# Chain steps over all four quadrants, one per attention unit, and another order for the last parts of y

## The chip, the cores and the metric

The kernel runs on one core of one Trainium2 chip. The metric is the device time of one execution in microseconds (us).

## The reference

Two decoder layers on 512 tokens of 1024 columns, then a last norm. In each layer one input projection feeds four head groups of 256 columns; their gated outputs stand side by side in y, and one output projection adds y to x.

```
def hybrid_layer(x, norm_w, w_in, w_out, ...):
    h = rmsnorm(x, norm_w)
    p_rwkv, p_conv, p_moba, p_ret = split(h @ w_in)
    y_rwkv = rwkv7_time_mix(p_rwkv) * silu(gate)   # state recurrence over time, then a norm with weight and bias, plus a bonus
    y_conv = short_conv_mix(p_conv) * silu(gate)   # B * conv_w3(C * h)
    y_moba = moba_attention(p_moba, rel_bias) * silu(gate)
    y_ret = retention_chunkwise(p_ret) * silu(gate)
    y = concatenate([y_rwkv, y_conv, y_moba, y_ret])
    return x + y @ w_out
```

The recurrence of RWKV (four heads of 64) is computed in eight chunks of 64 tokens: within a chunk by matrix products, from chunk to chunk by a chain, state(c+1) = w_end(c) * (GT(c) state(c)) + HP(c).

## The kernel before

y lies transposed in eight tiles of 128 rows: parts 0 and 1 are RWKV, 2 and 3 convolution, 4 and 5 attention, 6 and 7 retention. PE (TensorE) runs one long stream of fp32r matmuls of 128x512. A projection job (L770, L772, L773) has 24 of them, in four quarters of six: each product of fp32 quality is the sum of three, high by high, high by low, and low by high. The output product (L1233 to L1235) has eight weight tiles in each layer: out0 to out3 give the first 512 columns of the result, out4 to out7 the others, and each takes a pair of parts of y, in the order of `Y_ORDER`. In between stand blocks of small matmuls. An attention unit has scores (L1020), a turn (transposes, L1031) and values (L1047). RWKV has chunk_h (L1115, L1116), chunk_q (L1113), chunk_y1 (L1118, L1119), six chain steps (L1135) and chunk_y (L1148).

`layer_steps()` writes the order by hand: a slot is half a job, `mid[i]` stands between its two quarters, `after[i]` behind them. Every engine goes through this one list and does its own part of each step, in order. A step waits on semaphores for other engines.

Weights come by DMA from SP's one queue, in the order of use, into two buffers `w_raw`. ACT (ScalarE) makes the high part `w_hi` (L1307), POOL (GpSimd) the low part `w_lo` (L706), in two halves for each tile; only then may the next tile but one be loaded, and PE waits for the low part ahead of each output tile. DVE (VectorE) does most elementwise work. `split_y` makes the high part of one part of y on ACT (L1584) and the low part on DVE (L2035). Ahead of the weights of out4, SP loads x back into the rows that y used, row group by row group, and for this it waits for the low parts of y, two at a time:

```
if j == len(TILES) + 4:
    for n, t in enumerate(ROW_ORDER):
        sp.wait_ge(*at("y_split", layer, 2 * n + 2))
        load(x_rows[:, t, :], ..., f"x_back{t}")
```

So the weights of out4 to out7 lie behind the eighth `split_y` of the layer.

Of the kernel before, what the change touches and what calls it, by code (L numbers as in the profile page):

```python
# [36 lines left out]
N = 64  # L37
# [104 lines left out]
def layer_steps():  # L142

    s = [("k_pair",)]
    s += [("shift", "k0"), ("shift", "k1"), ("kk_input",), ("shift", "wa"), ("shift", "r0"), ("kk_square",),
          ("kk_norm",), ("kk_unit", 0), ("lora_tanh",), ("shift", "r1"), ("kk_unit", 1), ("lora",), ("shift", "v0"), ("decay_scan",), ("shift", "v1"),
          ("decay_exp",), ("factors", 0), ("gate", "rwkv", 0), ("factors", 1), ("gate", "rwkv", 1), ("factors", 2)]

    s += [("copy", "rq0"), ("copy", "rq1"), ("bonus",), ("rotate", "rq0"),
          ("copy", "rk0"), ("rotate", "rq1"), ("scores", 0), ("scores", 1), ("copy", "rk1"), ("rotate", "rk0"), ("to_rows", "v"), ("scores", 2),  # L150
          ("scores", 3), ("wide", 0, 0), ("wide", 0, 1), ("rotate", "rk1"), ("wide", 0, 2), ("wide", 0, 3),
          ("to_rows", "kap"), ("to_rows", "bet"), ("block_rows", 0), ("wide", 1, 0), ("wide", 1, 1), ("wide_out", 0), ("wide_out", 1),
          ("to_rows", "alp"), ("block_rows", 1), ("wide", 1, 2), ("wide", 1, 3), ("wide_out", 2), ("centre_v",), ("wide_out", 3), ("to_rows", "rk"),
          ("block_rows", 2)]

    last = [("gate", "ret", 0), ("gate", "ret", 1)] + [("copy", j) for j in ("mq0", "mk0", "mq1", "mk1")] + [("gate", "moba", 0), ("gate", "moba", 1)]
    last += [("conv_c", 0), ("conv_c", 1), ("conv_h", 0), ("conv_h", 1), ("conv_b", 0), ("conv_b", 1), ("gate", "conv", 0), ("gate", "conv", 1)]
    slots = 2 * len(last)  # L160
    mid, after = [[] for _ in range(slots)], [[] for _ in range(slots)]
    after[0] += [("retain_state",), ("retain_scores",)]
    after[1] += [("retain_sum",), ("inverse_eye",)]
    after[2] += [("retain_inner",), ("chunk_b",)]
    after[7] += [("ret_low",)]
    for i, step in [(INV0, ("inverse_x",)), (INV0, ("retain_past",)), (INV0, ("retain_out", 0)),
                    (INV0 + 1, ("inverse_y",)), (INV0 + 1, ("inverse_yt",)), (INV0 + 1, ("retain_out", 1)),
                    (INV0 + 2, ("corner_x",)), (INV0 + 3, ("corner_t",)), (9, ("ret_stat",)), (10, ("chunk_uw",)),
                    (11, ("chunk_gh",)), (17, ("chunk_y1",)), (21, ("ln_square",)), (22, ("ln_var",))]:
        mid[i].append(step)  # L170
    for c in range(1, NCH - 1):


        if c % 2:
            mid[12 + c].insert(0, ("chain", c))
    mid[13].append(("chunk_h",))
    after[9] += [("ret_root",), ("ret_recip", 0)]
    for u in range(UNITS + 1):


        if u > 0:
            mid[11 + 2 * u].append(("attend_turn", u - 1))
            after[11 + 2 * u].append(("attend_values", u - 1))
            if u % 3 == 0:
                after[11 + 2 * u].append(("attend_out", u // 3 - 1))
# [5 lines left out]
    mid[15][1:1] = [("chunk_q",), ("queries",)]  # L191
    after[19].append(("chunk_y",))
    for i, step in [(10, ("ret_recip", 1)), (11, ("ret_recip", 2)), (12, ("ret_recip", 3)), (13, ("ret_finish", 0)), (14, ("ret_finish", 1)),
                    (21, ("conv_taps", 0)), (24, ("conv_taps", 1)), (22, ("ln_recip", 0)), (23, ("ln_recip", 1)), (25, ("ln_recip", 2)), (26, ("ln_recip", 3)),
                    (26, ("ln_scale", 0)), (27, ("ln_scale", 1)), (28, ("rwkv_finish", 0))]:
# [22 lines left out]
    return step[1]  # L218


Y_ORDER = [6, 7, 4, 5, 0, 1, 2, 3]
ROW_ORDER = [3, 2, 0, 1]
STEPS = layer_steps()


def bank_jobs():
# [20 lines left out]
    for step in STEPS:  # L247
# [51 lines left out]
            layer += [("later0", 5, 1), ("later1", 6, 1)]  # L299
        elif kind == "chunk_q":  # L300
            layer += [("q0", 6, 1), ("q1", 5, 1)]
        elif kind == "chunk_y1":
            layer += [("y0", 5, 1), ("y1", 6, 2)]
        elif kind == "chain":
            layer.append((f"chain{step[1]}", 7, 1))
# [18 lines left out]
def trunk_kernel(nc, x, norm_w, w_in, w_out, rwkv_mu, rwkv_w0, rwkv_w2, rwkv_a0, rwkv_a2, rwkv_k_k,  # L324
# [25 lines left out]
    with ExitStack() as ctx:  # L350
# [91 lines left out]
        def s(name):  # L442
# [13 lines left out]
            "rotated": 4, "logit_max": 16, "prob": 16, "prob_norm": 16, "first_state": 1, "ln_sq": 2,  # L456
# [258 lines left out]
        def _(pe):  # L715
# [37 lines left out]
            for layer in range(DEPTH):  # L753
# [337 lines left out]
                def chunk_q():  # L1091
                    by_chunk("q", "q", range(NT))

                def chunk_y1():
                    by_chunk("y", "y", range(NT))

                def by_chunk(what, job, blocks):

                    U, W = UW[:, :, 0, :], UW[:, :, 1, :]
                    banks = [begin(f"{job}{c}", layer) for c in range(2)]  # L1100
                    for p in range(2):
                        for t in blocks:
                            for hh in range(2):
                                h = 2 * p + hh
                                m = t * HEADS + h
                                for c in range(2):
                                    r = slice(64 * c, 64 * c + 64)
                                    o = banks[c][head_rows(hh ^ c if what == "y" else hh), (p * NT + t) * CH:(p * NT + t + 1) * CH]
# [14 lines left out]
                def chain(c):  # L1123
# [3 lines left out]
                            pe.wait_ge(*read(j, layer))  # L1127
                        pe.wait_ge(*at("first_state", layer))
                    else:
                        pe.wait_ge(*read(f"chain{c - 1}", layer))  # L1130
                    b = begin(f"chain{c}", layer)
# [4 lines left out]
                    end(ins, f"chain{c}", layer)  # L1136

                def chunk_y():
                    pe.wait_ge(*read(f"chain{NCH - 2}", layer))
# [492 lines left out]
        def _(dve):  # L1632
# [57 lines left out]
            for layer in range(DEPTH):  # L1690
# [50 lines left out]
                def factors(part):  # L1741
# [29 lines left out]
                        placed(AR[:, 0], chunks(KN), flat[:, :, 0:CH], "alpha")  # L1771
                    else:
                        placed(AR[:, 1], chunks(R), flat[:, :, 1:CH + 1], "rho")
                        mark(dve.tensor_copy(w_end[:].rearrange("p a c -> p (a c)").unsqueeze(2), flat[:, :, CH:CH + 1]))
# [144 lines left out]
                def chunk_gh():  # L1919
# [8 lines left out]
                    dve.tensor_copy(ST[:, :, 1, :], HP[:, :, 0, :]).then_inc(s("first_state"), 1)  # L1928

                def chunk_h():  # L1930
                    decayed("later", slice(1, NT))
# [9 lines left out]
                        ins.then_inc(done(f"q{c}", layer), 1)  # L1941

                def chain(c):
                    dve.wait_ge(*full(f"chain{c}", layer))
# [3 lines left out]
                    b = ps(f"chain{c}", layer)  # L1948
                    for p in range(2):
                        ins = stt(ST[:, p, c + 1, :], b[:, p * N:(p + 1) * N], w_end[:, p, c:c + 1], HP[:, p, c, :], ALU.mult, ALU.add)  # L1950
                    ins.then_inc(done(f"chain{c}", layer), 1)

                def chunk_y():
                    dve.wait_ge(*full("y1", layer))
# [201 lines left out]
```

## Time and profile before

| | |
|---|---|
| time, median of 3 runs | 575.93 us (575.54 to 576.25) |
| profiled execution, its own time | 576.12 us |
| its span, first to last instruction | 574.3 us |
| PE busy | 565.8 us, 99% of the span |
| DVE, ACT, POOL busy | 379.9, 277.8, 249.5 us |
| mean granted clock of PE | 0.998 |

The span is what the rows below show; 1.8 us of the execution's time lie around it. A busy PE is not a PE at its peak: in the profile matmuls overlap, so the start of one row to the start of the next is what counts. PE, PEld (weight load), DVE, ACT and POOL are engines, SP is the queue of DMAs, and L12 is line 12 of the kernel.

### The profile page before, as it was taken

How to read it: one execution, taken by the hardware profiler on the slowest of the kernel's cores; microseconds unless marked ns; L12 is line 12 of the kernel's file. 1: busy time of each engine (PE TensorE's matmuls, PEld its weight loads, DVE VectorE, ACT ScalarE, POOL GpSimd, SP SyncE). 2: the span in 40 equal slices, each digit the busy share in tenths (PEclk: the TensorE clock that was granted, in tenths of full speed). 3: DMA queues.
4: the chain of work that ended last, by engine and by line, in shares of the span. 5: the costliest groups of instructions: out<-in, count | busy, mean ns of one | idle time of the engine just before them, and what ended most of it. 6: DMA issues, size and time to landing. Idle time of an engine off the chain costs nothing. (4 is left out here: it accounts for less than half of the span.)

```text
span 574.3 us, 12717 instructions
## 1 busy us (share of the span) xinstructions
PE 565.8 (99%) x5230; PEld 461.7 (80%) x5230; DVE 379.9 (66%) x644; ACT 277.8 (48%) x555; POOL 249.5 (43%) x197
## 2 busy tenths in 40 slices
PE   8999999999999999999999999999999999999995
PEld 6978888888877777888898788888888777788884
DVE  4989986482488557774444897947436865778173
ACT  6486241343574474534657643324357335735253
POOL 4937552044941322536335455402386313145340
PEclk9999999999999999999999999999999999999999
DMA  9546634056432122354544433332743321224513
GB/s 281 160 125 204 218 99 111 9 130 149 107 81 75 39 75 72 100 180 130 162 123 134 111 78 107 89 69 59 163 128 80 79 71 39 73 75 147 181 43 143
DMA packets 103374, 64.58 MB, mean 112 GB/s; under 512 B 29152, under 2 KB 94228, under 8 KB 103317
## 3 DMA queue, kind: packets, MB, share of 16 engines
q1 hardware_dynamic: 103316, 63.77, 39.9%
q8 instruction: 42, 0.69, 0.5%
q14 instruction: 16, 0.12, 0.1%
HBM read 55.61 MB, written 8.14 MB: 111 GB/s over the span
## 5 line engine op out<-in xcount | busy, mean ns | idle before, releaser
L706 POOL TENSOR_TENSOR w_lo<-w_raw,w_hi 128x512 fp32r<-128x512 f32 x156 | 216.7, 1408 | 282.2 <-ACT w_hi L1307 280.7
L770 PE MATMUL bank<-act_hi,w_hi 128*128 128x512 f32 x432 | 173.2, 401 | 0.0
L773 PE MATMUL bank<-act_lo,w_hi 128*128 128x512 f32 x432 | 168.5, 390 | 0.0
L772 PE MATMUL bank<-act_hi,w_lo 128*128 128x512 f32 x416 | 162.3, 390 | 0.0
L1307 ACT ACTIVATE w_hi<-w_raw 128x512 fp32r<-128x512 f32 x140 | 80.2, 621 | 78.3 <-PE bank L869 28.2
L770 PEld LDWEIGHTS bank<-act_hi,w_hi 128*128 128x128 f32 x432 | 81.1, 188 | 24.8 <-issue 8.4
L773 PEld LDWEIGHTS bank<-act_lo,w_hi 128*128 128x128 f32 x432 | 81.1, 188 | 17.4
L772 PEld LDWEIGHTS bank<-act_hi,w_lo 128*128 128x128 f32 x416 | 78.2, 188 | 14.9
L1233 PE MATMUL bank<-w_hi,act_hi 128*128 128x512 f32 x128 | 50.0, 391 | 0.0
L1235 PE MATMUL bank<-w_hi,act_lo 128*128 128x512 f32 x128 | 49.8, 389 | 0.0
L1234 PE MATMUL bank<-w_lo,act_hi 128*128 128x512 f32 x128 | 49.8, 389 | 0.0
L2040 DVE TENSOR_TENSOR x_or_y<-x_or_y,bank 128x512 f32<-128x512 f32 x16 | 11.0, 688 | 37.1 <-PE bank L1235 37.1
L1235 PEld LDWEIGHTS bank<-w_hi,act_lo 128*128 128x128 f32 x128 | 24.0, 188 | 5.0
L1234 PEld LDWEIGHTS bank<-w_lo,act_hi 128*128 128x128 f32 x128 | 24.0, 188 | 4.9
L1233 PEld LDWEIGHTS bank<-w_hi,act_hi 128*128 128x128 f32 x128 | 24.0, 188 | 4.9
L1476 ACT ACTIVATE pages<-pages,small 128x128 f32<-128x128 f32 (+3 forms) x32 | 17.9, 559 | 19.0 <-DVE small L1861 19.0
L867 PE MATMUL bank<-w_hi,act_hi 128*128 128x512 f32 x64 | 25.5, 398 | 0.0
L869 PE MATMUL bank<-w_hi,act_lo 128*128 128x512 f32 x64 | 25.0, 390 | 0.0
L868 PE MATMUL bank<-w_lo,act_hi 128*128 128x512 f32 x64 | 24.9, 390 | 0.0
L1482 ACT ACTIVATE pages<-bank 128x384 f32<-128x384 f32 (+1 forms) x24 | 11.3, 527 | 26.4 <-PE bank L1031 26.3
L1381 ACT ACTIVATE x_or_y<-bank 128x512 f32<-128x512 f32 x16 | 9.6, 598 | 30.0 <-PE bank L773 30.0
L1415 ACT ACTIVATE pages<-bank 128x512 f32<-128x512 f32 x16 | 9.6, 599 | 27.7 <-PE bank L773 27.7
(223 smaller groups left out, 946.2 us busy)
## 6 DMA issues: line engine op xcount, KB each, us to landing
w_raw<-in_w_in_dram SPq DMA_DIRECT2D x62, 512.0 KB, 4.0
w_raw<-in_w_out_dram SPq DMA_DIRECT2D x16, 512.0 KB, 3.8
pages<-in_x_dram SPq DMA_DIRECT2D x4, 512.0 KB, 6.2
x_or_y<-in_x_dram SPq DMA_DIRECT2D x4, 512.0 KB, 3.9
x_scratch<-x_or_y SPq DMA_DIRECT2D x4, 512.0 KB, 3.1
x_or_y<-x_scratch SPq DMA_DIRECT2D x4, 512.0 KB, 3.7
out_dram<-pages SPq DMA_DIRECT2D x8, 256.0 KB, 2.2
bias_scratch<-pages SPq DMA_DIRECT2D x1, 1280.0 KB, 7.5
```

The source lines that it names most:

```text
L706: ins = pool.tensor_tensor(low, raw, w_hi[:, i % HI, k, 0:n].bitcast(F32), ALU.subtract)
L770: mm(b[:, :], hi, act_hi[:, k, :], start=n == 0, stop=False)
L772: mm(b[:, :], lo, act_hi[:, k, :], start=False, stop=False)
L773: ins = mm(b[:, :], hi, act_lo[:, k, :], start=False, stop=n == KT - 1)
L867: mm(o, act_hi[:, n, tc], w_hi[:, :, n, :], start=n == 0, stop=False)
L868: mm(o, act_hi[:, n, tc], w_lo[:, :, n, :], start=False, stop=False)
L869: ins = mm(o, act_lo[:, n, tc], w_hi[:, :, n, :], start=False, stop=n == KT - 1)
L1233: mm(b[:, :], act_hi[:, k, tc], hi[:, wc], start=first, stop=False)
L1234: mm(b[:, :], act_hi[:, k, tc], lo[:, wc], start=False, stop=False)
L1235: ins = mm(b[:, :], act_lo[:, k, tc], hi[:, wc], start=False, stop=last)
L1307: go(w_hi[:, i % HI, k, 0:n], w_raw[:, i % RAW, k, 0:n], ACT.Copy).then_inc(s("w_high"), 1)
L1476: go(pb, pb, ACT.Exp, bias=row_max[:, n:n + 1], accum_out=row_sum[:, n:n + 1]).then_inc(s("prob"), 1)
```

## The change

A chain step's four products of 64x64 go to two banks: pair p = 0 to bank 7 as before, pair p = 1 to the projection bank that is not in use, with its two heads' rows exchanged, so that the step uses all four 64x64 quadrants of the array and not the two on the diagonal. DVE finishes a step with three operations for two. The six chain steps spread over the six attention units, one ahead of each unit's scores. Turns and values come one slot later; chunk_h, chunk_q and the halves of chunk_y1 stand behind the chain or the scores; chunk_y goes behind the last values. `Y_ORDER` puts convolution's parts (2, 3) ahead of RWKV's (0, 1); and scale and affine of RWKV's norm (`ln_scale`), and `rwkv_finish`, move to the end of the layer.

```diff
@@ layer_steps
-                    (11, ("chunk_gh",)), (17, ("chunk_y1",)), (21, ("ln_square",)), (22, ("ln_var",))]:
+                    (11, ("chunk_gh",)), (25, ("ln_square",))]:
...
-            mid[11 + 2 * u].append(("attend_turn", u - 1))
-            after[11 + 2 * u].append(("attend_values", u - 1))
+            mid[12 + 2 * u].append(("attend_turn", u - 1))
+            after[12 + 2 * u].append(("attend_values", u - 1))
...
-        if u in (1, 2, 3):
-            after[11 + 2 * u].append(("chain", 2 * u))
         if u < UNITS:
-            (after[11 + 2 * u] if u else mid[10]).append(("attend_scores", u))
-            (mid[12 + 2 * u] if u else after[11]).append(("attend_norm", u))
...
+            after[12 + 2 * u].append(("chain", u + 1))
+            (after[12 + 2 * u] if u else mid[10]).append(("attend_scores", u))
+            (mid[13 + 2 * u] if u else after[11]).append(("attend_norm", u))
+    after[12].append(("chunk_h",))
+    after[14].append(("chunk_q",))
...
+    after[16].append(("chunk_y1", 0))
+    after[18].append(("chunk_y1", 1))
+    after[24].append(("chunk_y",))
+    after[26].append(("ln_var",))
...
-    s += [("split_y", k) for k in Y_ORDER[:4]] + [("rwkv_finish", 1), ("split_y", 0), last[-1], ("conv_out", 0), ("split_y", 1), ("conv_out", 1)]
+    s += [("split_y", k) for k in Y_ORDER[:4]] + [("ln_scale", 0), ("ln_scale", 1), last[-1], ("conv_out", 0), ("conv_out", 1), ("split_y", 2), ("split_y", 3), ("rwkv_finish", 0), ("rwkv_finish", 1)]
...
-Y_ORDER = [6, 7, 4, 5, 0, 1, 2, 3]
-ROW_ORDER = [3, 2, 0, 1]
+Y_ORDER = [6, 7, 4, 5, 2, 3, 0, 1]
+ROW_ORDER = [3, 2, 1, 0]
@@ PE, chain
-                            r = slice(64 * hh, 64 * hh + 64)
-                            ins = mm(b[r, p * N:(p + 1) * N], GT[r, p, c, :], ST[r, p, c, :], start=True, stop=True)
+                            r = head_rows(hh)
+                            ins = mm(banks[p][head_rows(hh ^ p), 0:N], GT[r, p, c, :], ST[r, p, c, :], start=True, stop=True)
@@ DVE, chain
-                    for p in range(2):
-                        ins = stt(ST[:, p, c + 1, :], b[:, p * N:(p + 1) * N], w_end[:, p, c:c + 1], HP[:, p, c, :], ALU.mult, ALU.add)
+                    stt(ST[:, 0, c + 1, :], b[0][:, 0:N], w_end[:, 0, c:c + 1], HP[:, 0, c, :], ALU.mult, ALU.add).then_inc(done(f"chain{c}_0", layer), 1)
+                    for hh in range(2):
+                        o = head_rows(1 - hh)
+                        ins = stt(ST[head_rows(hh), 1, c + 1, :], b[1][o, 0:N], w_end[o, 1, c:c + 1], HP[o, 1, c, :], ALU.mult, ALU.add)
```

What an engine's order of instructions becomes is shown at three places; x4 means four alike in a row. The first is PE around chunk_q. Before, one block holds a chain step (L1135), chunk_q (L1113) and a turn (L1031) between two projection quarters (L770 to L773):

```order
L773 MATMUL bank<-act_lo,w_hi 128x512
L1135 MATMUL bank<-pages 64x64 x4
L1113 MATMUL bank<-pages 64x64 x32
L1031 MATMUL bank<-constants,pages 128x128 x6
L770 MATMUL bank<-act_hi,w_hi 128x512
L772 MATMUL bank<-act_hi,w_lo 128x512
L773 MATMUL bank<-act_lo,w_hi 128x512
```

In the changed kernel (line numbers of PE ahead of the chain's are smaller by one) the block that holds chunk_q (L1112) opens with values (L1046) and has chain and scores (L1019) ahead of it:

```order
L772 MATMUL bank<-act_lo,w_hi 128x512
L1046 MATMUL bank<-pages 64x128 x6
L1135 MATMUL bank<-pages 64x64 x4
L1019 MATMUL bank<-pages 64x384 x4
L1112 MATMUL bank<-pages 64x64 x32
L769 MATMUL bank<-act_hi,w_hi 128x512
L771 MATMUL bank<-act_hi,w_lo 128x512
```

The chain step moved in between values and scores, chunk_q behind the scores, and the turn stands by itself in a later quarter.

The second is ACT around the last attention unit: exponentials (L1476), the square roots of the norm's variance (`ln_var`, L1567, with a table load), the copies of the turned tile (L1482) for which PE's values wait, high parts of weights (L1307) and an affine step of convolution (L1491). Before:

```order
L1491 ACTIVATE pages<-pages,params 128x512
L1476 ACTIVATE pages,small<-pages,small 128x512 x2
L1567 ACT_TABLE_LOAD
L1567 ACTIVATE pages<-bank,units 128x512 x2
L1482 ACTIVATE pages<-bank 128x512 x2
L1307 ACTIVATE w_hi<-w_raw 128x512 x2
```

In the changed kernel these lines are L1477, L1483, L1308 and L1492, and L1521 copies RWKV's finished y (chunk_y):

```order
L1477 ACTIVATE pages,small<-pages,small 128x512 x2
L1308 ACTIVATE w_hi<-w_raw 128x512 x2
L1492 ACTIVATE pages<-pages,params 128x512
L1483 ACTIVATE pages<-bank 128x512 x2
L1521 ACTIVATE pages<-bank 128x8x64
L1521 ACTIVATE pages<-bank 64x8x64
```

`ln_var` is gone from the place between the exponentials and the copies, and the weights and the affine step of the next job stand there now.

The third is DVE at the end of a layer: the low parts of y (L2035), `rwkv_finish` (L2030 with the L1879 behind it), the gate of the last job (L1789), and `conv_out` (the other L1879). Before:

```order
L2035 TENSOR_TENSOR act_lo<-x_or_y,act_hi 128x512 x4
L2030 TENSOR_TENSOR pages<-pages 128x512
L1879 SCALAR_TENSOR_TENSOR x_or_y<-pages,x_or_y 128x512
L2035 TENSOR_TENSOR act_lo<-x_or_y,act_hi 128x512
L1789 SCALAR_TENSOR_TENSOR x_or_y<-x_or_y,bank 128x512
L1879 SCALAR_TENSOR_TENSOR x_or_y<-pages,x_or_y 128x512
L2035 TENSOR_TENSOR act_lo<-x_or_y,act_hi 128x512
L1879 SCALAR_TENSOR_TENSOR x_or_y<-pages,x_or_y 128x512
L2035 TENSOR_TENSOR act_lo<-x_or_y,act_hi 128x512 x2
```

In the changed kernel the low parts are L2043, `ln_scale` is L2034, the gate L1792, `rwkv_finish` L2038 and the product with the gate L1882:

```order
L2043 TENSOR_TENSOR act_lo<-x_or_y,act_hi 128x512 x4
L2034 TENSOR_TENSOR pages<-pages 128x512 x2
L1792 SCALAR_TENSOR_TENSOR x_or_y<-x_or_y,bank 128x512
L1882 SCALAR_TENSOR_TENSOR x_or_y<-pages,x_or_y 128x512 x2
L2043 TENSOR_TENSOR act_lo<-x_or_y,act_hi 128x512 x2
L2038 TENSOR_TENSOR pages<-pages 128x512
L1882 SCALAR_TENSOR_TENSOR x_or_y<-pages,x_or_y 128x512
L2038 TENSOR_TENSOR pages<-pages 128x512
L1882 SCALAR_TENSOR_TENSOR x_or_y<-pages,x_or_y 128x512
L2043 TENSOR_TENSOR act_lo<-x_or_y,act_hi 128x512 x2
```

`ln_scale` and both `rwkv_finish` now stand among the last instructions ahead of the eighth low part, which comes behind everything else.

## Rows read from the trace of the kernel before

**Rows 1.** The page: busy time by engine, and the clock in 40 slices.
```profile
PE 565.8 (99%) x5230; PEld 461.7 (80%) x5230; DVE 379.9 (66%) x644; ACT 277.8 (48%) x555; POOL 249.5 (43%) x197
...
PEclk9999999999999999999999999999999999999999
```

**Rows 2.** Waits of PE: line, awaited; us in total, times, longest.
```profile
PE bank L1047 <- ACT pages L1482: 0.3, 2, 0.2
```

**Rows 3.** Timeline of PE, chain 1 and chunk_h: start, us, instruction.
```profile
171.38 0.45 PE L1135 MATMUL bank<-pages 64*64 64x64 f32 x8
171.67 0.33 PE L1115 MATMUL bank<-pages 64*64 64x64 f32 x6
```

**Rows 4.** Timeline of PE, the block with chain 3, chunk_q and a turn.
```profile
181.33 0.39 PE L773 MATMUL bank<-act_lo,w_hi 128*128 128x512 f32 x1
181.65 0.38 PE L1135 MATMUL bank<-pages 64*64 64x64 f32 x5
...
181.93 1.10 PE L1113 MATMUL bank<-pages 64*64 64x64 f32 x62
182.96 0.87 PE L1031 MATMUL bank<-constants,pages 128*128 128x128 f32 x6
183.59 0.47 PE L770 MATMUL bank<-act_hi,w_hi 128*128 128x512 f32 x1
```

**Rows 5.** Timeline of PE, a turn that stands alone.
```profile
202.58 0.82 PE L1031 MATMUL bank<-constants,pages 128*128 128x128 f32 x6
203.16 0.48 PE L770 MATMUL bank<-act_hi,w_hi 128*128 128x512 f32 x1
```

**Rows 6.** Timeline of ACT, copies of the last unit's turned tile.
```profile
221.79 1.09 ACT L1482 ACTIVATE pages<-bank 128x512 f32<-128x512 f32 x2
```

**Rows 7.** Timeline of PE: layer 0, start of out0; out7's first use.
```profile
246.23 0.39 PE L1233 MATMUL bank<-w_hi,act_hi 128*128 128x512 f32 x1
...
276.15 0.39 PE L1233 MATMUL bank<-w_hi,act_hi 128*128 128x512 f32 x1
```

**Rows 8.** Timeline of DVE, end of layer 0.
```profile
243.18 3.82 DVE L2035 TENSOR_TENSOR act_lo<-x_or_y,act_hi 128x512 fp32r<-128x512 f32 x4 [0.87 <-ACT act_hi L1584]
246.93 0.68 DVE L2030 TENSOR_TENSOR pages<-pages 128x512 f32<-128x512 f32 x1
...
248.25 1.78 DVE L2035 TENSOR_TENSOR act_lo<-x_or_y,act_hi 128x512 fp32r<-128x512 f32 x1
...
250.55 1.18 DVE L1879 SCALAR_TENSOR_TENSOR x_or_y<-pages,x_or_y 128x512 f32<-128x512 f32 x1
...
253.69 0.69 DVE L2035 TENSOR_TENSOR act_lo<-x_or_y,act_hi 128x512 fp32r<-128x512 f32 x1 [0.15 <-ACT act_hi L1584]
```

**Rows 9.** Timeline of ACT: norm's affine, last gate, out7's high part.
```profile
236.87 0.82 ACT L1553 ACTIVATE pages<-pages,params 128x512 f32<-128x512 f32 x1
...
246.43 0.60 ACT L1381 ACTIVATE x_or_y<-bank 128x512 f32<-128x512 f32 x1 [1.20 <-PE bank L773]
...
270.36 1.15 ACT L1307 ACTIVATE w_hi<-w_raw 128x512 fp32r<-128x512 f32 x2 [1.64 <-DMA w_raw<-in_w_out_dram]
```

**Rows 10.** Timeline of POOL: low parts of out3, out4/5, out6/7.
```profile
247.69 3.50 POOL L706 TENSOR_TENSOR w_lo<-w_raw,w_hi 128x512 fp32r<-128x512 f32 x2 [2.44 <-ACT w_hi L1307]
261.06 5.02 POOL L706 TENSOR_TENSOR w_lo<-w_raw,w_hi 128x512 fp32r<-128x512 f32 x4 [9.88 <-ACT w_hi L1307]
268.34 6.41 POOL L706 TENSOR_TENSOR w_lo<-w_raw,w_hi 128x512 fp32r<-128x512 f32 x4 [2.26 <-ACT w_hi L1307]
```

**Rows 11.** Timeline of SP's queue: x back (L526), weights of out4 to out7.
```profile
245.83 8.91 SPq L526 DMA_DIRECT2D x_or_y<-in_x_dram  x4
254.79 11.69 SPq L548 DMA_DIRECT2D w_raw<-in_w_out_dram  x4
```

**Rows 12.** Timeline of POOL, layer 1: low parts of out6 and out7.
```profile
547.04 6.40 POOL L706 TENSOR_TENSOR w_lo<-w_raw,w_hi 128x512 fp32r<-128x512 f32 x4 [2.03 <-ACT w_hi L1307]
```

**Rows 13.** Timeline of PE, layer 1: first use of out7.
```profile
554.59 0.39 PE L1233 MATMUL bank<-w_hi,act_hi 128*128 128x512 f32 x1
```

More of the change, by code:

```diff
@@ L181, in layer_steps @@
         if u > 0:
-            mid[11 + 2 * u].append(("attend_turn", u - 1))
-            after[11 + 2 * u].append(("attend_values", u - 1))
+            mid[12 + 2 * u].append(("attend_turn", u - 1))
+            after[12 + 2 * u].append(("attend_values", u - 1))
             if u % 3 == 0:
-                after[11 + 2 * u].append(("attend_out", u // 3 - 1))
-        if u in (1, 2, 3):
-            after[11 + 2 * u].append(("chain", 2 * u))
+                after[12 + 2 * u].append(("attend_out", u // 3 - 1))
         if u < UNITS:
-            (after[11 + 2 * u] if u else mid[10]).append(("attend_scores", u))
-            (mid[12 + 2 * u] if u else after[11]).append(("attend_norm", u))
[L191 to L195, printed above, removed]
+            after[12 + 2 * u].append(("chain", u + 1))
[3 more added lines that the diff above has]
+    after[14].append(("chunk_q",))
+    mid[15].append(("queries",))
+    after[16].append(("chunk_y1", 0))
+    after[18].append(("chunk_y1", 1))
+    after[24].append(("chunk_y",))
+    after[26].append(("ln_var",))
+    for i, step in [(10, ("ret_recip", 1)), (11, ("ret_recip", 2)), (12, ("ret_recip", 3)), (13, ("ret_finish", 0)), (15, ("ret_finish", 1)),
+                    (21, ("conv_taps", 0)), (24, ("conv_taps", 1)), (26, ("ln_recip", 0)), (26, ("ln_recip", 1)), (27, ("ln_recip", 2)), (28, ("ln_recip", 3)),
+                    ]:
         after[i].append(step)
@@ L301, in bank_jobs @@
             layer += [("q0", 6, 1), ("q1", 5, 1)]
-        elif kind == "chunk_y1":
+        elif kind == "chunk_y1" and step[1] == 0:
             layer += [("y0", 5, 1), ("y1", 6, 2)]
         elif kind == "chain":
-            layer.append((f"chain{step[1]}", 7, 1))
+            layer += [(f"chain{step[1]}_0", 7, 1), (f"chain{step[1]}_1", 1 - place_of[projections[-1]], 1)]
         elif kind == "retain_scores":
@@ L1092, in chunk_q, with chunk_y1, by_chunk @@
                     by_chunk("q", "q", range(NT))
-                def chunk_y1():
-                    by_chunk("y", "y", range(NT))
-                def by_chunk(what, job, blocks):
+                def chunk_y1(p):
+                    by_chunk("y", "y", range(NT), (p,))
+                def by_chunk(what, job, blocks, pairs=(0, 1)):
                     U, W = UW[:, :, 0, :], UW[:, :, 1, :]
-                    banks = [begin(f"{job}{c}", layer) for c in range(2)]
-                    for p in range(2):
+                    banks = [begin(f"{job}{c}", layer) if 0 in pairs else ps(f"{job}{c}", layer) for c in range(2)]
+                    for p in pairs:
                         for t in blocks:
@@ L1107, in by_chunk @@
                                     r = slice(64 * c, 64 * c + 64)
[L1108 removed]
+                                    o = banks[c][head_rows(hh ^ {"y": c, "h": p}.get(what, 0)), (p * NT + t) * CH:(p * NT + t + 1) * CH]
                                     bet, kap, v = (rows[x][r, t, h * N:(h + 1) * N] for x in ("bet", "kap", "v"))
@@ L1129, in chain @@
                     else:
-                        pe.wait_ge(*read(f"chain{c - 1}", layer))
-                    b = begin(f"chain{c}", layer)
+                        for p in range(2):
+                            pe.wait_ge(*read(f"chain{c - 1}_{p}", layer))
+                    banks = [begin(f"chain{c}_{p}", layer) for p in range(2)]
                     for p in range(2):
                         for hh in range(2):
-                            r = slice(64 * hh, 64 * hh + 64)
-                            ins = mm(b[r, p * N:(p + 1) * N], GT[r, p, c, :], ST[r, p, c, :], start=True, stop=True)
-                    end(ins, f"chain{c}", layer)
+                            r = head_rows(hh)
+                            ins = mm(banks[p][head_rows(hh ^ p), 0:N], GT[r, p, c, :], ST[r, p, c, :], start=True, stop=True)
+                        end(ins, f"chain{c}_{p}", layer)
                 def chunk_y():
-                    pe.wait_ge(*read(f"chain{NCH - 2}", layer))
+                    for p in range(2):
+                        pe.wait_ge(*read(f"chain{NCH - 2}_{p}", layer))
                     for c in range(2):
@@ L1927, in chunk_gh @@
                         dve.wait_ge(*read(f"h{c}", layer))
-                    dve.tensor_copy(ST[:, :, 1, :], HP[:, :, 0, :]).then_inc(s("first_state"), 1)
+                    dve.tensor_copy(ST[:, 0, 1, :], HP[:, 0, 0, :]).then_inc(s("first_state"), 1)
+                    for hh in range(2):
+                        dve.tensor_copy(ST[head_rows(hh), 1, 1, :], HP[head_rows(1 - hh), 1, 0, :]).then_inc(s("first_state"), 1)
                 def chunk_h():
@@ L1943, in chain @@
                 def chain(c):
-                    dve.wait_ge(*full(f"chain{c}", layer))
+                    for p in range(2):
+                        dve.wait_ge(*full(f"chain{c}_{p}", layer))
                     if c == 2:
@@ L1947, in chain @@
                             dve.wait_ge(*read(f"later{x}", layer))
-                    b = ps(f"chain{c}", layer)
-                    for p in range(2):
-                        ins = stt(ST[:, p, c + 1, :], b[:, p * N:(p + 1) * N], w_end[:, p, c:c + 1], HP[:, p, c, :], ALU.mult, ALU.add)
-                    ins.then_inc(done(f"chain{c}", layer), 1)
+                    b = [ps(f"chain{c}_{p}", layer) for p in range(2)]
+                    stt(ST[:, 0, c + 1, :], b[0][:, 0:N], w_end[:, 0, c:c + 1], HP[:, 0, c, :], ALU.mult, ALU.add).then_inc(done(f"chain{c}_0", layer), 1)
+                    for hh in range(2):
+                        o = head_rows(1 - hh)
+                        ins = stt(ST[head_rows(hh), 1, c + 1, :], b[1][o, 0:N], w_end[o, 1, c:c + 1], HP[o, 1, c, :], ALU.mult, ALU.add)
+                    ins.then_inc(done(f"chain{c}_1", layer), 1)
                 def chunk_y():
```

12 lines of the change are left out of this document (5 added, 7 removed).

## The prediction

> **What bounds the kernel.** I read the page first: PE is busy 99% of the span and its granted clock stands in the top tenth in all 40 slices [rows 1], which is the level of 2.4 GHz. So the time is the length of PE's stream, and two things can change it: how much PE does, and whether something it waits for comes late. The list of waits, read next, shows that around the attention units PE waits for only one thing, the copies of the turned tile, for 0.3 us in all, in two places [rows 2]. Third, the timeline of PE shows what each small block costs; a quarter's matmuls begin 0.227 us apart, which is the unit below. Last, since the change reorders the end of the layer, I followed the weights of out4 to out7 back through POOL, ACT and SP's queue to DVE there [rows 7 to 11].
>
> All sums are made against the profiled execution, 576.12 us (span 574.3), and carried over to the median, 575.93.
>
> **The chain step.** Chain 1 begins at 171.38 and the next kind of matmul at 171.67: 0.29 us for eight passes of 64x64 [rows 3]. They lie on the two diagonal quadrants, four deep. Chunk_q uses all four quadrants, and there 62 such passes take from 181.93 to 182.96, 0.0166 us each [rows 4]; eight at this rate are 0.13. The most a step can save is thus 0.15, the least nothing. The start of the first pass does not halve, so I take 0.12, near the upper end because chunk_q has the same shape and type. Twelve steps: -1.4 us (0 to -1.8). DVE's third operation in each step costs PE nothing as long as the state is wanted only at the next chain step, a slot or more behind; without that cover a step would cost at most a pass of 128x512, 0.69 [rows 8], and this one has half of its rows and an eighth of its columns.
>
> The second bank is the projection bank that is not in use. Its former job has ended two quarters (2.7 us, 12 times 0.227) ahead of the chain, and the gate that reads such a bank takes 0.60 on ACT [rows 9] and 0.7 on DVE, so I charge no wait; if a reader came late, chain and scores behind it would stand on PE.
>
> **The regrouping.** The last projection matmul ahead of the block with chain 3 begins at 181.33 and the block at 181.65: 0.32 in place of 0.227, so going into a block of 64 rows costs 0.09. The turn at its end takes 0.63, from 182.96 to 183.59 [rows 4]; one that stands alone takes 0.58 [rows 5]. Two such blocks, opened by chain 3 and chain 5, vanish as blocks: chain steps go in between values and scores, chunk_q and the halves of chunk_y1 behind scores, turns stand alone. Each saves 0.09 of entry, 0.05 of the turn, and about 0.06 of the chain's first pass, which in the middle of a block lies over its neighbours (an estimate: a quadrant's pass in chunk_q, 4 x 0.0166). That is 0.2, twice in a layer; turn 0, which leaves the block of chunk_h, costs 0.05 more. I take -0.35 a layer, -0.7 in all (0 to -0.9). The other small matmuls are the same as before, only elsewhere.
>
> **Waits at units 4 and 5.** The 0.3 us of [rows 2] go, since ACT's passes for the norm (L1561, L1562) no longer stand ahead of unit 4's copies; in their place ACT now does a pair of weight passes (1.15, as in the last of [rows 9]) and a pass for convolution between unit 5's exponentials and the copies, which take 1.09 [rows 6]. Before, the table load and the square roots stood there. The values of unit 5 come a slot after its scores as before, and by these passes the copies end some 0.1 to 0.5 us a layer too late. I charge 0.2 a layer against the 0.15 that goes (0 to 0.5).
>
> PE's gain is thus 1.4 + 0.7 = 2.1, less 0.1 for these waits: **-2.0 us** (-0.6 to -2.7).
>
> **The end of the layer.** Here something comes later. In layer 0 out0 begins at 246.23 [rows 7]. Before, the last low part of y ends at 253.69 + 0.69 = 254.38 [rows 8]. SP's queue stands still at the loads of x until then, and at 254.79 the loads of out4 to out7 begin [rows 11]. POOL has the low parts of out4 and out5 by 261.06 + 5.02 = 266.08, and of out7 by 268.34 + 6.41 = 274.75 [rows 10]. PE takes out7 up at 276.15 [rows 7]: 1.40 us to spare. In layer 1 it is 547.04 + 6.40 = 553.44 [rows 12] against 554.59 [rows 13]: 1.15. These margins are all the cover there is.
>
> In the changed order DVE is free of the first four low parts at 243.18 + 3.82 = 247.00, and the next operation begins 0.07 ahead of that end [rows 8], so a pass of 0.68 counts 0.61. Two ln_scale: 248.2. On ACT each affine pass takes 0.82 and the last gate 0.60 [rows 9], and the gate now stands behind both: first affine to 248.5, second to 249.3, gate to 249.9. DVE's gate product cannot begin ahead of that and ends at 250.5. Ten operations follow (two conv_out, two low parts, four of rwkv_finish, two low parts): 6.1, and 0.15 of waiting for ACT as in [rows 8], 256.8. Before, POOL's low part of out3 ran at 247.69 for 3.50 us, and two DVE passes that read and write SBUF alone took 1.78 and 1.18 in that time and not 0.68 [rows 8, 10]: 1.6 more. That low part needs out3's high part, which ACT makes behind the gate; it now runs from about 250.5, again over such passes. So 258.4, 4.0 later than 254.38. Without any collision it is 2.4, with half as much again 4.8.
>
> The Trainium skill says the same of that collision, and limits it: in "SBUF — State Buffer", section "Who interferes with whom", the port pair that VectorE and GpSimd share is taken whole for one instruction, and the other one waits to its end. By that rule two POOL passes cost DVE at most twice a POOL pass, some 2.5 us as an estimate from that page's rule and the 1.26 of a POOL pass, in place of my 1.6, and the eighth low part would come at 259.3. The trace agrees with the rule as far as it goes: the two slow passes (1.78 and 1.18) lie inside POOL's two.
>
> Everything in SP's queue then slips by 4.0. The low part of out4 was ready at about 263.6 (half of the four passes) and is now at 267.6; out4 is wanted 96 matmuls behind out0, at 246.23 + 21.76 = 267.99. Just in time. Out5's comes at 266.08 + 4.0 = 270.1, and only then is out7's load issued. Before, the high part of out7 began 270.36 - 266.08 = 4.3 later [rows 9, 10], so now at about 274.4. POOL begins out6 at 272.3 and needs 1.6 for each half while DVE works on the residual: 275.5, where PE wants it six matmuls ahead of out7, at 274.79. Out7's halves follow at 1.26 each: 278.0 against 276.15. PE stands for 1.85 us in layer 0, and with 0.25 less margin for 2.1 in layer 1: **+3.9 us**. With 2.4 in place of 4.0 the same steps give 0.3 to 0.7 a layer, with 4.8 about 2.8: +0.6 to +5.7 in all. The first products of RWKV's parts are not late: out3 begins 72 matmuls behind out0, at 262.6, and the parts are ready at 258.4. What stands behind the end of layer 0 (the turn of the next layer's tiles) and of layer 1 (the stores) follows PE, so nothing gives the time back.
>
> Sum: -2.0 + 3.9 = +1.9, or **577.8 us**.
>
> **The rivals.** (a) The weights stay hidden: faster. The place is the eighth low part of y. If it ends no more than about 1.2 us later than before, at 255.6 or earlier, out7 is still ready and only PE's gain is left: 575.93 - 2.0 = 573.9. For it speaks that the loads of out4 and out5 now meet fewer loads of x, which go out earlier in pairs; against it, that eleven passes behind the gate alone bring 2.4.
> (b) A part of the stall: DVE collides little, or out7's load lands faster, and PE stands for some 1 us in each layer: -2.0 + 2.0, 575.9, no change.
> (c) The chain gives nothing, and the stall comes: 577.8 + 1.4 = 579.2. The place is the chain's banks: in each of them both heads, which lie on different row halves of the array, still write. A rule of the Trainium skill speaks for it: "TensorEngine Tiling (Array Packing)", section "Gotcha 1: PSUM Pressure", has it that row tiles which differ cannot use one PSUM bank at the same time, by which two matmuls of a bank would go one after the other, before and after. Against it: with one bank the eight passes took 0.29 [rows 3], 0.036 each, while in chunk_q a quadrant is given a pass every 4 x 0.0166 = 0.066 us [rows 4], about twice 0.036; so two ran side by side in that one bank.
>
> **Chances.** Likeliest case 0.5, (a) 0.2, (b) 0.2, (c) 0.1. The prediction is the likeliest case's 577.8, whose own range is 576.9 to 579.6. What a measurement here can tell from no change is 0.2%, or 1.15 us: faster is below 574.8, slower above 577.1. Slower then has (c) and nearly all of the likeliest case, 0.57; faster has (a) and a little of (b), 0.22; the rest, 0.21, is the same. The range that leaves out half of (a) and the far end of (c) is 574.0 to 579.8.
>
> **What would show it.** In the changed profile: chain steps of about 0.17 us from L1135 to the scores, if the quadrants work side by side; no block that begins with a chain step but that of chunk_h; the last L2043 of layer 0 some 12 us behind out0 and not 8; SP's weights of out4 right behind it; and in the waits of PE the matmuls of the output product waiting for POOL's L706, about 2 us in each layer. I am wrong if that wait is missing or under 0.5 us (then (a)), if DVE's passes at the end stay at 0.68, or if the chain's passes still come 0.036 apart.

## The result

| | before | changed |
|---|---|---|
| time, median of 5 runs | 575.87 us (575.54 to 576.25) | 579.35 us (578.8 to 580.16) |
| profiled execution, its own time | 576.12 us | 579.27 us |
| its span | 574.3 us | 577.5 us |

The changed kernel is slower: ratio 1.0058, 95% interval 1.0046 to 1.0069, some 3.5 us. The prediction was 577.8 us, slower, in a range up to 579.8.

The waits of PE in the changed kernel (line, what was awaited, us in total, times, longest) have two new causes around the attention units and the output product, and the old one has grown:

```profile
PE bank L1234 <- POOL w_lo L705: 2.4, 2, 1.2
...
PE bank L1046 <- ACT pages L1483: 0.7, 2, 0.4
...
PE bank L1030 <- DVE pages L1874: 0.4, 2, 0.2
```

The first is the output product (L1234) waiting for the low parts of its weights, the last the turn of attention unit 5 waiting for DVE's softmax, and the middle one the values behind it. Before, L1047 waited 0.3 in all [rows 2]. The wait view counts only part of the standing; starts of rows give it in full.

**The end of layer 0.** PE's timeline in the changed kernel, first products of out0, out6 and out7, and of out7 in layer 1:

```profile
245.97 0.39 PE L1234 MATMUL bank<-w_hi,act_hi 128*128 128x512 f32 x1
...
274.30 0.39 PE L1236 MATMUL bank<-w_hi,act_lo 128*128 128x512 f32 x1
274.83 0.50 PE L1234 MATMUL bank<-w_hi,act_hi 128*128 128x512 f32 x1
275.17 0.40 PE L1235 MATMUL bank<-w_lo,act_hi 128*128 128x512 f32 x1
...
276.10 0.39 PE L1236 MATMUL bank<-w_hi,act_lo 128*128 128x512 f32 x1
277.68 0.50 PE L1234 MATMUL bank<-w_hi,act_hi 128*128 128x512 f32 x1 [1.19 <-POOL w_lo L705]
...
557.60 0.49 PE L1234 MATMUL bank<-w_hi,act_hi 128*128 128x512 f32 x1 [1.19 <-POOL w_lo L705]
```

From out0 to out7 it is 31.71 us, and was 29.92 [rows 7]: 1.79 more, in two pieces, ahead of out6 (0.53 between starts and not 0.23) and of out7 (1.58). In layer 1 out0 starts at 526.15 (524.67 before), so that from out0 to out7 it is 31.45, and was 29.92 [rows 13]: 1.53 more. Out0 of layer 0 itself starts only 0.26 earlier, and from out7 to the out0 of layer 1 it is 248.47 for 248.52, 0.05 less. So 0.31 is won and 3.32 lost ahead of the two out7, and some 0.1 more behind the second one makes up the span's 3.2.

DVE at the end of layer 0 in the changed kernel, which answers to [rows 8]:

```profile
242.92 3.82 DVE L2043 TENSOR_TENSOR act_lo<-x_or_y,act_hi 128x512 fp32r<-128x512 f32 x4 [0.87 <-ACT act_hi L1585]
246.66 1.28 DVE L2034 TENSOR_TENSOR pages<-pages 128x512 f32<-128x512 f32 x2
249.41 0.69 DVE L1792 SCALAR_TENSOR_TENSOR x_or_y<-x_or_y,bank 128x512 f32<-128x512 f32 x1 [1.47 <-ACT x_or_y L1382]
250.01 2.39 DVE L1882 SCALAR_TENSOR_TENSOR x_or_y<-pages,x_or_y 128x512 f32<-128x512 f32 x2
252.33 2.38 DVE L2043 TENSOR_TENSOR act_lo<-x_or_y,act_hi 128x512 fp32r<-128x512 f32 x2
...
258.13 0.69 DVE L2043 TENSOR_TENSOR act_lo<-x_or_y,act_hi 128x512 fp32r<-128x512 f32 x1 [0.16 <-ACT act_hi L1585]
```

Read it from above: after ln_scale DVE stands 1.47 us for the gate, which ACT does only behind the two affine passes; then two pairs of passes take 2.39 and 2.38, where two passes of 0.68 overlapping a little take 1.28, so 2.2 us more in all, while POOL makes a low part (250.04 to 253.55, below); and the eighth low part ends at 258.82, 12.85 behind out0. Before it was 254.38 - 246.23 = 8.15 [rows 7, 8]. ACT, POOL and SP's queue beside it:

```profile
247.38 1.52 ACT L1554 ACTIVATE pages<-pages,params 128x512 f32<-128x512 f32 x2 [2.93 <-DVE pages L2034]
248.81 0.57 ACT L1382 ACTIVATE x_or_y<-bank 128x512 f32<-128x512 f32 x1
```

```profile
250.04 3.51 POOL L705 TENSOR_TENSOR w_lo<-w_raw,w_hi 128x512 fp32r<-128x512 f32 x2 [5.06 <-ACT w_hi L1308]
...
272.24 2.54 POOL L705 TENSOR_TENSOR w_lo<-w_raw,w_hi 128x512 fp32r<-128x512 f32 x2 [1.77 <-ACT w_hi L1308]
275.10 2.52 POOL L705 TENSOR_TENSOR w_lo<-w_raw,w_hi 128x512 fp32r<-128x512 f32 x2 [0.32 <-ACT w_hi L1308]
```

```profile
245.56 13.61 SPq L525 DMA_DIRECT2D x_or_y<-in_x_dram  x4
259.22 11.65 SPq L547 DMA_DIRECT2D w_raw<-in_w_out_dram  x4
```

The loads of x take SP's queue from 245.56 to 259.17, and the weights of out4 follow at 259.22 (before: 254.79 [rows 11]). POOL's low part of out7 is ready at 275.10 + 2.52 = 277.62, and PE goes on at 277.68.

**The chain and its surroundings.** PE in the changed kernel, chain 1 with chunk_h, and later the block with chain 2, scores and chunk_q:

```profile
169.98 0.34 PE L1135 MATMUL bank<-pages 64*64 64x64 f32 x8
170.15 0.33 PE L1114 MATMUL bank<-pages 64*64 64x64 f32 x6
...
178.29 0.88 PE L1046 MATMUL bank<-pages 128*64 128x128 f32 x12
179.09 0.34 PE L1135 MATMUL bank<-pages 64*64 64x64 f32 x8
179.26 0.83 PE L1019 MATMUL bank<-pages 64*64 64x384 f32 x8
179.91 1.11 PE L1112 MATMUL bank<-pages 64*64 64x64 f32 x64
180.95 0.50 PE L769 MATMUL bank<-act_hi,w_hi 128*128 128x512 f32 x1
```

A chain step takes 0.17 us to the next kind of matmul where it took 0.29 [rows 3]. Attention unit 5, on DVE, ACT and PE:

```profile
213.54 2.50 DVE L1899 SCALAR_TENSOR_TENSOR pages<-pages,params 128x512 f32<-128x512 f32 x2 [0.79 <-ACT pages L1492]
216.07 0.28 DVE L1955 SCALAR_TENSOR_TENSOR pages<-bank,chunk_decay,pages 128x64 f32<-128x64 f32 x1
216.39 0.58 DVE L1958 SCALAR_TENSOR_TENSOR pages<-bank,chunk_decay,pages 64x64 f32<-64x64 f32 x2
217.00 0.69 DVE L1859 SCALAR_TENSOR_TENSOR pages<-bank,bias 128x512 f32<-128x512 f32 x1
...
220.81 0.49 DVE L1874 TENSOR_SCALAR pages<-pages,small 128x512 f32<-128x512 f32 x1
221.22 0.68 DVE L1892 TENSOR_TENSOR pages<-pages,bank 128x512 f32<-128x512 f32 x1
```

```profile
221.93 0.73 ACT L1492 ACTIVATE pages<-pages,params 128x512 f32<-128x512 f32 x1 [0.30 <-DVE pages L1892]
222.56 1.06 ACT L1483 ACTIVATE pages<-bank 128x512 f32<-128x512 f32 x2
```

```profile
221.35 0.66 PE L1030 MATMUL bank<-constants,pages 128*128 128x128 f32 x4 [0.20 <-DVE pages L1874]
...
223.77 1.09 PE L1046 MATMUL bank<-pages 128*64 128x128 f32 x16 [0.36 <-ACT pages L1483]
```

Taps 0 of convolution (L1899) hold DVE until 216.04; chain 6 (0.28 and 0.58) comes next, and only then unit 5's bias. The softmax ends at 221.30 and PE's second half of the turn starts at 221.35. On ACT the copies stand behind the affine step, which waits for a DVE product (L1892) that itself stands behind the softmax; PE's values start at 223.77, as the copies end.

### The profile page after: what moved, and what is told of

Its sections match the earlier page's. It is cut to its first block, busy times and chain, and to the rows that moved or that the text cites. A ratio compares the mean times of both kernels' runs of the same rounds, so it can differ in the third digit from the quotient of the medians.

```text
span 577.5 us, 12757 instructions
## 1 busy us (share of the span) xinstructions
PE 565.6 (98%) x5230; PEld 461.2 (80%) x5230; DVE 388.4 (67%) x664; ACT 277.4 (48%) x555; POOL 249.6 (43%) x197
## 4 chain that ended last, share of the span: by engine, by line
PE 75%; DVE 9%; POOL 5%; DMA 5%; ACT 3%; issue 2%; SPq 0%; POOLq 0%; ACTq 0%; DVEq 0%
PE bank L769 16%; PE bank L772 15%; PE bank L771 14%; POOL w_lo L705 4%; DMA w_raw<-in_w_out_dram 3%; PE bank L866 3%; PE bank L867 3%; PE bank L868 3%; DVE act_lo L2043 2%; PE bank L1234 2%; PE bank L1236 2%; PE bank L1235 2%; PE bank L1046 2%; PE bank L930 2%; PE bank L945 1%
## 5 line engine op out<-in xcount | busy, mean ns | idle before, releaser
L705 POOL TENSOR_TENSOR w_lo<-w_raw,w_hi 128x512 fp32r<-128x512 f32 x156 | 216.9, 1410 | 284.6 <-ACT w_hi L1308 283.2
L1308 ACT ACTIVATE w_hi<-w_raw 128x512 fp32r<-128x512 f32 x140 | 80.1, 621 | 69.1 <-PE bank L868 28.2
L1234 PE MATMUL bank<-w_hi,act_hi 128*128 128x512 f32 x128 | 50.4, 394 | 2.5 <-POOL w_lo L705 2.4
L1477 ACT ACTIVATE pages<-pages,small 128x128 f32<-128x128 f32 (+3 forms) x32 | 17.9, 559 | 46.5 <-DVE small L1864 46.5
L1234 PEld LDWEIGHTS bank<-w_hi,act_hi 128*128 128x128 f32 x128 | 24.0, 188 | 8.9 <-POOL w_lo L705 4.1
L700 POOL TENSOR_TENSOR w_hi<-w_raw,units 128x512 fp32r<-128x512 f32 (+1 forms) x20 | 20.9, 1043 | 6.3 <-DMA w_raw<-in_w_in_dram 6.3
```

The costliest lines, as they stand in the source:

```text
L700: pool.tensor_tensor(w_hi[:, i % HI, k, 0:n], raw, one.unsqueeze(2).to_broadcast([P, H, n]), ALU.mult).then_inc(s("w_high_pool"), 1)
L705: ins = pool.tensor_tensor(low, raw, w_hi[:, i % HI, k, 0:n].bitcast(F32), ALU.subtract)
L1234: mm(b[:, :], act_hi[:, k, tc], hi[:, wc], start=first, stop=False)
L1308: go(w_hi[:, i % HI, k, 0:n], w_raw[:, i % RAW, k, 0:n], ACT.Copy).then_inc(s("w_high"), 1)
```

## The experiments

The theory: PE's loss at the end of the layer is the queue, the weights held behind the eighth low part of y; and a part of the gain is eaten at unit 5 by the order of instructions on DVE and ACT. Rivals: POOL and DVE are too busy there whatever the queue does; four quadrants give nothing. Each time is a median, beside runs of the kernel before on the same chip (575.9 to 576.0). Where a run is set against the changed kernel, that is its 579.35 above, measured beside a kernel before of 575.87.

**e1: x back behind the weights of out5.**

```
-                    if j == len(TILES) + 4:
+                    if j == len(TILES) + 6:
```

> The changed kernel, with one edit: the four loads of x back stand behind the weights of out5 in SP's queue and no longer ahead of those of out4. If the loss is the queue (the weights of out4 to out7 held behind the eighth low part of y), PE's waits for POOL's low part of out6 and out7, 1.9 us in layer 0 and 1.7 in layer 1, go to nothing while the eighth low part stays at some 12.9 us behind out0: about 575.8 us. Rival: POOL and DVE are simply too busy at the end of the layer, whatever the queue does; then the waits stay above 1 us a layer and the time above 578.

Measured: 575.55 us, ratio to before 0.9993 (0.9985 to 1.0002). The wait for L705 on L1234 is gone from PE's list; the waits of unit 5 stay at 0.7 and 0.4. In its trace, the first load of x in SP's queue, now behind the weights of out5, the end of DVE's work on y, and POOL's part of out6 and out7:

```profile
254.33 0.43 SPq L525 DMA_DIRECT2D x_or_y<-in_x_dram  x1
```

```profile
257.95 0.69 DVE L2043 TENSOR_TENSOR act_lo<-x_or_y,act_hi 128x512 fp32r<-128x512 f32 x1 [0.15 <-ACT act_hi L1585]
```

```profile
266.58 5.96 POOL L705 TENSOR_TENSOR w_lo<-w_raw,w_hi 128x512 fp32r<-128x512 f32 x4 [2.98 <-ACT w_hi L1308]
```

DVE's last low part is as late as before the edit (12.85 behind out0, which starts at 245.79), POOL as busy, but out7's low part is there at 272.54 and not 277.62, and from out0 to out7 it is 29.92 again in both layers. So the lateness of y itself costs PE nothing, and 3.8 us were the queue. The rival falls.

**e2: the gate ahead of ln_scale.**

```
-... [("ln_scale", 0), ("ln_scale", 1), last[-1], ("conv_out", 0), ...
+... [last[-1], ("ln_scale", 0), ("ln_scale", 1), ("conv_out", 0), ...
```

> The changed kernel, with the gate of the last job ahead of ln_scale on every engine at the end of the layer, queue as in the changed kernel. If what counts is when the eighth low part is done, it comes some 2 us earlier (about 10.7 us behind out0, as the DVE rows give it when ACT's two affine passes no longer stand ahead of the gate), and PE's wait falls from 1.9 to 0 to 0.6 us a layer: 576.0 to 577.0 us. If the place of ln_scale has no part in it, the time stays at 579.3.

Measured: 576.54 us, 1.001 (1.0001 to 1.0018). Out0 and the last low part in its trace:

```profile
245.36 0.39 PE L1234 MATMUL bank<-w_hi,act_hi 128*128 128x512 f32 x1
```

```profile
256.37 0.69 DVE L2043 TENSOR_TENSOR act_lo<-x_or_y,act_hi 128x512 fp32r<-128x512 f32 x1 [0.16 <-ACT act_hi L1585]
```

The eighth low part comes 11.70 behind out0 and not 12.85, a good 1 us later than I expected of it, and yet the time is the expected one: 2.8 us of 3.8 are back. PE stands for only as much as exceeds its margin, so the last microsecond of lateness cost most: with y 3.55 later than before, out0 to out7 takes 30.22, 0.30 more, and with y 4.70 later 31.71, 1.79 more.

**e7: RWKV's parts ahead of convolution's again.** `Y_ORDER` and `ROW_ORDER` as before, and

```
-... last[-1], ("conv_out", 0), ("conv_out", 1), ("split_y", 2), ("split_y", 3), ("rwkv_finish", 0), ("rwkv_finish", 1)]
+... ("rwkv_finish", 0), ("rwkv_finish", 1), ("split_y", 0), ("split_y", 1), last[-1], ("conv_out", 0), ("conv_out", 1)]
```

> The changed kernel, but at the end of the layer RWKV's parts ahead of convolution's, as before: both rwkv_finish and their low parts, then the gate, conv_out and the low parts of convolution; ln_scale stays behind the first four parts. rwkv_finish can then run while ACT is at the gate. By the DVE rows the eighth low part comes about 10.8 us behind out0 and not 12.9, and PE's wait falls to 0 to 0.6 us a layer: 576.2 to 577.0 us. If convolution ahead of RWKV has no part in the loss, the time stays at 579.3.

Measured: 576.79 us, 1.0013 (1.0004 to 1.0021); PE's wait for L705 is 0.6 in two places. With the same work but rwkv_finish where ACT is busy elsewhere, 2.6 us come back. The eighth low part comes 11.87 behind out0 (257.72 against 245.85): earlier than 12.85, but later than the 10.8 expected; DVE's two products of conv_out take 3.45 us there. The order of the loads of x goes back as well, so the order of y's parts alone is not priced.

**e6: e1's edit in the kernel before.**

> The kernel before, with x back behind the weights of out5, as in e1. There PE waits for no output weights (they are ready 1.2 to 1.4 us ahead), so if the queue matters only through that margin: no change, 575.9 within 0.4. If earlier output weights are worth something by themselves, it is faster by more than 1 us, and e1 showed less of the change than I think.

Measured: 575.96 us, 1.0002 (0.9993 to 1.001). Earlier weights are worth nothing where they were in time, so e1 showed the change's own loss.

**e4: unit 5 set free.** Taps 0 on DVE go behind the softmax, and ACT's affine step of the second conv_h behind the turn's copies:

```
-                    (21, ("conv_taps", 0)), ...
+                    (23, ("conv_taps", 0)), ...
@@ ACT
                 def conv_h(p):
                     weight_high(f"ch{p}", layer)
+                    if p == 0:
+                        conv_first(p)
+
+                def conv_taps(p):
+                    if p == 1:
+                        conv_first(p)
+
+                def conv_first(p):
                     act.wait_ge(*read(f"ch{p}", layer))
...
```

> The changed kernel, with two edits at attention unit 5: convolution's taps 0 on DVE go behind unit 5's softmax and no longer ahead of chain 6 and unit 5's bias, and ACT's affine step of convolution's second half goes behind the copies of the turned tile. If the waits of turn 5 (0.45 us a layer) and values 5 (0.48) are these queues' order, both go: 1.8 us less, 577.5. Rival: chain 6's third DVE operation is what delays unit 5; then turn 5 still waits 0.3 or more a layer and the gain is 1.0 at most.

Measured: 577.78 us, 1.0036 (1.0024 to 1.0048), 1.6 less than the changed kernel by the medians (1.3 by the ratios; the two intervals just overlap). Both waits are gone from PE's list; the wait for L705 stays (2.5). In its trace the values start right in the stream, at 222.67 with no idle time ahead:

```profile
222.67 1.09 PE L1046 MATMUL bank<-pages 128*64 128x128 f32 x16
```

**e8: taps alone.** The first edit of e4 only.

> The changed kernel with the first edit of e4 alone: taps 0 on DVE behind unit 5's softmax. Turn 5's wait goes (0.35 to 0.45 us a layer); the values 5 wait for ACT's copies, which still stand behind the affine step, so they keep most of their 0.48, or get more of it as PE is there sooner. 578.5 to 579.2 us; if the copies' delay came only from DVE's lateness, 577.8 as in e4.

Measured: 578.66 us, 1.0049 (1.0036 to 1.0062), 0.7 less, which by itself is not clear of noise. The turn no longer waits, the values still do (0.36 us each). The traces give the sizes: from PE's first scores to the values of unit 5 it is 63.52 us in the changed kernel, 63.18 here and 62.75 in e4, and the same to 0.01 in layer 1. Two queues, two waits, worth 0.34 and 0.43 us a layer.

**e3: the chain on two quadrants again**, in the changed kernel:

```
-                            ins = mm(banks[p][head_rows(hh ^ p), 0:N], GT[r, p, c, :], ST[r, p, c, :], start=True, stop=True)
+                            ins = mm(banks[p][head_rows(hh), 0:N], GT[r, p, c, :], ST[r, p, c, :], start=True, stop=True)
```

with the copies of w_end and of the first state and DVE's part as before the change (two operations a step), and chunk_h's rows not exchanged.

> The changed kernel, but each chain step on the two diagonal quadrants again (two banks kept, rows not exchanged, DVE with two operations a step). By the prediction's price, 0.12 us a step, the kernel is 1.4 us slower: 580.8. By the traces, in which a step that opens a block fell from 0.28 to 0.165 but one in the middle of a block already overlapped the scores behind it (0.17 to the first of them), it is 0.4 to 0.8 us slower, 579.7 to 580.2, less what DVE's missing third operation gives. If four quadrants give nothing: 579.3 or faster.

Measured: 579.5 us, 1.0059 (1.0046 to 1.0072): no difference from the changed kernel. But its trace shows two differences that cancel. PE, the block of chain 2 (the scores, L1019, begin while passes of the chain still follow), and DVE ahead of unit 5:

```profile
178.59 0.88 PE L1046 MATMUL bank<-pages 128*64 128x128 f32 x12
179.40 0.38 PE L1135 MATMUL bank<-pages 64*64 64x64 f32 x5
179.57 0.53 PE L1019 MATMUL bank<-pages 64*64 64x384 f32 x1
179.57 0.22 PE L1135 MATMUL bank<-pages 64*64 64x64 f32 x1
...
179.62 0.23 PE L1135 MATMUL bank<-pages 64*64 64x64 f32 x2
...
180.26 1.16 PE L1112 MATMUL bank<-pages 64*64 64x64 f32 x64
181.35 0.50 PE L769 MATMUL bank<-act_hi,w_hi 128*128 128x512 f32 x1
```

```profile
216.48 0.28 DVE L1951 SCALAR_TENSOR_TENSOR pages<-bank,chunk_decay,pages 128x64 f32<-128x64 f32 x1
216.68 0.28 DVE L1952 SCALAR_TENSOR_TENSOR pages<-bank,chunk_decay,pages 128x64 f32<-128x64 f32 x1
217.26 0.69 DVE L1857 SCALAR_TENSOR_TENSOR pages<-bank,bias 128x512 f32<-128x512 f32 x1 [0.30 <-PE bank L1019]
```

The block takes 181.35 - 178.59 = 2.76 us, and 180.95 - 178.29 = 2.66 on four quadrants: 0.10 for a step. From the first scores PE comes to unit 5's turn in 60.78 us, 0.47 later than in the changed kernel (60.31). But there it does not wait, PE's list has only 0.5 for the values (0.7), and these start 63.45 us behind the first scores, for 63.52. So what four quadrants win on PE is lost again at unit 5. On DVE chain 6 takes 216.96 - 216.48 = 0.48 us here and 216.97 - 216.07 = 0.90 in the changed kernel; here DVE then waits 0.30 for PE's scores, there it goes on at once and is itself the late one. By these rows its third operation takes up about what PE won; no run has four quadrants with two operations, so that share is read and not tested.

**e5 and e10: e1 and e4 together**, run twice, the second time beside e9.

> The changed kernel with the edits of e1 (x back behind the weights of out5) and of e4 (taps 0 and the affine step out of unit 5's way). If the two losses are separate, their gains add: 579.35 - 3.8 - 1.6 = 574.0 us, faster than the kernel before by 0.3%. If taking one wait away only uncovers another, it stays above 575.

> The kernel of e5 once more, on the same chip as e9, so that the two can be set against each other: 574.1 us.

Measured: 574.07 us, 0.9970 (0.9958 to 0.9981), and 573.85, 0.9961 (0.9947 to 0.9974). The gains add: 3.8 and 1.6 expected, 5.3 measured in e5. Both kernels are beaten, the one before by 1.8 to 2.2 us. PE's whole list of waits in e5:

```profile
PE bank L739 <- POOL pages L679: 1.0, 1, 1.0
PE bank L733 <- DVE pages L1674: 0.6, 1, 0.6
```

**e9: e5 with the chain on two quadrants**, on the chip of e10.

> e5 with each chain step on the two diagonal quadrants, as in e3. There unit 5 no longer waits, so DVE's third operation costs nothing and the chain's price stands alone: by the blocks of e3's trace 0.10 us for each of the five steps in the middle of a block, 0.01 for the one ahead of chunk_h, 0.03 back in chunk_gh, 0.5 a layer, so 575.0 to 575.2 us. By the prediction's price, 0.12 for each of twelve steps, 575.5. If four quadrants give nothing at all, 574.1.

Measured: 574.72 us, 0.9979 (0.9970 to 0.9988), against e10's 573.85: the chain's quadrants are worth 0.9 us when no other engine's queue takes it back. The ranges of their runs (574.24 to 575.72, 573.43 to 574.04) do not overlap; an interval for this pair alone was not taken. In the traces PE comes from the first scores to unit 5's turn in 60.78 and 60.32 us, 0.46 a layer, which agrees. From chain 1 to chain 2, with chunk_h between them, it is 9.12 and 9.11.

## Why the prediction came out as it did

**The end of the layer: right in place and cause, and in size by two errors that cancel.** Predicted was the eighth low part 12.2 us behind out0, measured 12.85: 4.7 us later than before, near the upper bound of 4.8. PE's standing was put at 1.85 us in layer 0 and 2.1 in layer 1, 3.9 in all. Measured it is 1.79 and 1.53, or 1.9 and 1.7 with PE's slow start behind each stop; layer 1 loses less than layer 0 and not more. E1 gives 3.8. That the sum fits is in part luck. The collision of DVE with POOL came at a new place and cost 2.2 us for the 1.6 priced, so y came 0.6 later; and out6 and out7 were made faster than the prediction had it (2.54 and 2.52 a pair where [rows 10] had 6.41 for both), since DVE's work on the residual no longer ran beside them. The prediction also places both slow DVE passes of [rows 8] inside POOL's two; the second ends at 251.73, behind POOL's end at 251.19 [rows 10].

**The gate's place** was one of three causes of that lateness, beside both rwkv_finish at the end and the collision, of which only 0.6 is new. E2 and e7 move one each and get most of the loss back; no run takes the collision away, and its share is read from the rows. For what they are worth singly the loss is no sum: behind a margin, any of them decides.

**Rival (a)** needed an eighth low part at most 1.2 us later than before; it came 4.7 later, and e1 shows that with the queue turned even that is hidden. **Rival (b)** had PE stand for some 1 us in each layer, with little collision; both came out larger.

**The chain: right in kind, too large.** A step at the front of a block fell from 0.29 to 0.17, as said. But the prediction gave all twelve steps that price, and five of the six in a layer now lie in the middle of a block (three did before), where two idle quadrants let the scores begin under the chain: in e3 the first scores start at 179.57, before the chain's last passes. There a step wins 0.10 and not 0.12, and chain 1 wins 0.01, most likely because chunk_h could use the idle quadrants too. Measured 0.9 us in all (e9 against e10), not 1.4.

**Rival (c)** fell: with one bank for two row halves eight passes took 0.29 [rows 3], and with two such banks 0.17. In the changed kernel's trace the first passes of chain 1's four products, two to a bank, all begin from 169.98 to 170.00. The Trainium skill's rule in "TensorEngine Tiling (Array Packing)", "Gotcha 1: PSUM Pressure", is that different row tiles cannot use one PSUM bank at the same time; the trace does not agree with it.

**The step that failed: the waits at units 4 and 5.** The prediction charged 0.1 us for them, with the old waits set against the new. Measured: 1.6 us (e4), 0.77 a layer in its trace. It failed twice. The turn's wait had no term: unit 5's bias and softmax stand in DVE's queue behind taps 0 and chain 6. e8 moves taps 0 alone, and the wait goes (0.34 a layer). "DVE's third operation in each step costs PE nothing as long as the state is wanted only at the next chain step" looked at who waits for the chain, not at what stands behind it in that queue; by the rows the operation adds 0.42 there. And the values' wait was seen but put at 0.2 a layer, where ACT's affine step, itself waiting for a DVE product behind the softmax, made it 0.43 (e4 against e8). So PE's gain ahead of out0 was a net 0.26 us in layer 0 and not 1.0. With both waits and the queue taken out (e5, e10) the change brings 1.8 to 2.2 us, close to the 2.0 that the prediction had for PE, but made up otherwise: 0.9 from the chain, and 1.3 from the rest (e9, 574.72 against 576.02), that is the regrouping, put at 0.7, and the old waits of [rows 2], which went too. These two were not measured apart.

Nearly all of the error is on one side: the gain, put at 2.0 us, came out too large by some 1.5. The time came out 1.55 above the forecast, in its range.

## What to carry to other kernels

A step that makes something late costs nothing by itself; ask which queue stands behind its semaphore. Here four loads of x held four loads of weights that had nothing to do with them, and two places in that queue were worth 3.8 us, more than the 2 that the change brings without the loss. And when an engine gets one more operation, look at what stands behind it in that engine's order, not only at who waits for its result.

## What the runs showed that was not expected

After a wait PE does not go on at full pace: the first matmul of out6 and of out7 takes 0.50 us and not 0.39, and the next begins 0.34 behind it (274.83, 275.17) and not 0.23, 0.11 us more for each stop. The first matmul behind a block of small ones is long in the same way (0.47 at 183.59 [rows 4]).

And a matmul engine with idle quadrants hides some of their cost already: the 0.12 us that a chain step wins at the front of a block was worth 0.10 ahead of scores and 0.01 ahead of chunk_h, whose small products, it seems, had used the idle half.
